# Norm gains and ln_mix: loaded as rows and spread by TensorE instead of by repeating transfers

### What does this kernel compute?

```python
def rms_norm(x, g):
    y = x * rsqrt(mean(x * x, axis=-1) + EPS)
    return y * g

h = rms_norm(x, ln_mix)                                # ln_mix: 1024
q, kv, gate, gq, gk, gv, gg, ga = split(h @ w_in)
q = rms_norm(q.reshape(B, T, 2, 4, 64), q_norm)        # q_norm: 64
k_n = rms_norm(kv[:, :, 0::2], k_norm[:, None, :])     # k_norm: 3 x 64
kc = einsum('bnckd,c->bnkd', kb, cmp_pos_w[0])         # cmp_pos_w: 2 x 32
log_a = log_sigmoid(ga @ w_a2 + b_a) / GLA_TAU         # w_a2: 16 x 256, b_a: 256
...
o_g = rms_norm(o_g, gla_norm) * silu(gg)               # gla_norm: 128
```

### What does the change do?

`ln_mix` is loaded as eight rows of 128 numbers, transposed by TensorE into a PSUM bank and copied by ScalarE. The three gains are loaded into one row of one partition; a matmul with a row of ones spreads them over 128 partitions, and VectorE copies or scales them out of PSUM. The loads of `cmp_pos_w`, `w_a2` and `b_a` keep their form and are issued by SyncE, behind the weights of the first column piece and ahead of token tile 2. ScalarE issues no transfer at the start any more.

```diff
--- before.py
+++ after.py
@@ -275,6 +275,7 @@
         log_a = [softening[:, 2 + n, :] for n in range(2)]
         past_window = sb("past_window", [P, 2, 2 * QUADRANT - PAGE_BLOCKS])
         pooled.append(sb("pooled1", [P, 2 * KV_HEADS * HD]))
+        gain_row, ln_rows = gained[0:1, :], squares[:KT, :P]
         squares_x = softening[:, :, :].rearrange("p a c -> p (a c)")
 
         x_landed = [sem(f"x_landed{n}") for n in range(2)]
@@ -283,6 +284,7 @@
         ln_landed = sem("ln_mix_landed")
         cleared = sem("consts_cleared")
         gain_ready = sem("gain_ready")
+        gains_landed = sem("gain_rows_landed")
         sq_x_ready = sem("sq_x_ready")
         rstd_x_ready = sem("rstd_x_ready")
         x_hi_ready = sem("x_hi_ready")
@@ -338,11 +340,13 @@
             c, i = STEPS[m]
             return [("z", i)] if c == WIN_GATE and i < PROMPT_TILES else []
 
-        order = [("x_T", 0, 0), ("x_T", 0, 1)]
+        order = [("ln_T",), ("x_T", 0, 0), ("x_T", 0, 1)]
         for m, (c, i) in enumerate(STEPS):
             if c == 0 and i + 1 < TILES:
                 order += [("x_T", i + 1, 0), ("x_T", i + 1, 1)]
             order += [("main", m)]
+            if m == 0:
+                order += [("gains",)]
             if m >= 2:
                 order += posts(m - 2)
             if m >= 3:
@@ -489,12 +493,22 @@
 
             load_x(0)
             load_w(0, 0)
-            sp.dma_start(ln_col[:, :], a["ln_mix"].rearrange("l (k p) -> p (l k)", p=P),
-                         allow_slow_non_contiguous=True).then_inc(ln_landed, 16)
+            sp.dma_start(ln_rows, a["ln_mix"].rearrange("l (k p) -> (l k) p", p=P)).then_inc(ln_landed, 16)
             load_w(0, 1)
             load_x(1)
             load_w(0, 2)
             load_w(0, 3)
+            for at, row in ((0, a["q_norm"]), (HD, a["k_norm"].rearrange("l s d -> l (s d)")),
+                            (4 * HD, a["gla_norm"])):
+                sp.dma_start(gain_row[:, at:at + row.shape[-1]], row).then_inc(gains_landed, 16)
+            sp.wait_ge(cleared, 1)
+            for which in range(2):
+                for j in range(P // CMP_BLOCK):
+                    sp.dma_start(cmp_w[j * CMP_BLOCK:(j + 1) * CMP_BLOCK, which, j:j + 1],
+                                 a["cmp_pos_w"][0, which].rearrange("(c a) -> c a", a=1),
+                                 allow_slow_non_contiguous=True).then_inc(consts_landed, 16)
+            sp.dma_start(w_a2[:, :], a["w_a2"][0]).then_inc(consts_landed, 16)
+            sp.dma_start(b_a[:, :], a["b_a"]).then_inc(consts_landed, 16)
             load_x(2)
             load_w(1, 0)
             for m, (c, i) in enumerate(STEPS):
@@ -540,7 +554,7 @@
             for n in range(2):
                 sp.wait_ge(pooled_stored[n], 16 * DEC_BATCH // 2)
 
-        CONSTS = 13
+        CONSTS = 10
 
         @block.gpsimd
         def _(pool):
@@ -568,6 +582,7 @@
                     x_rstd(i + 1)
                 if m == 3:
                     pool.wait_ge(consts_landed, 16 * CONSTS)
+                    pool.wait_ge(gain_ready, 1)
                     pool.wait_ge(window_ready, 1)
                     at = QUADRANT - PAGE_BLOCKS
                     nc.gpsimd.tensor_copy(past_window[:, :, at:at + PAGE_BLOCKS], cmp_w[:, :, :]).then_inc(
@@ -700,11 +715,21 @@
                                                 stop=(g == QUADRANT_PAGES - 1), skip_group_check=True)
                 last.then_inc(cmp_read, 1)
 
+            pe.wait_ge(ln_landed, 16)
+            ring.wait_free(pe, "ln_T")
+            nc.tensor.transpose(ring.bank("ln_T")[:, :KT], ln_rows, identity[:KT, :KT]).then_inc(
+                ring.is_filled("ln_T"), 1)
             turn_x(0)
             for m, (c, i) in enumerate(STEPS):
                 if c == 0 and i + 1 < TILES:
                     turn_x(i + 1)
                 main(m)
+                if m == 0:
+                    pe.wait_ge(gains_landed, 16 * 3)
+                    pe.wait_ge(cleared, 2)
+                    ring.wait_free(pe, "gains")
+                    nc.tensor.matmul(ring.bank("gains")[:, :4 * HD + DV], ones_row[:, :], gain_row[:, :4 * HD + DV],
+                                     start=True, stop=True).then_inc(ring.is_filled("gains"), 1)
                 for n in cmp_groups(m):
                     pool_pages(n)
                 if m == 2:
@@ -827,19 +852,10 @@
                 nc.scalar.activation(log_a[i % 2][:, :], log_a[i % 2][:, :], ACT.Ln, bias=1.0).then_inc(soft_step, 1)
 
             nc.scalar.preload_act_table_set("natural_log_exp_and_others")
-            act.wait_ge(cleared, 1)
-            for which in range(2):
-                for j in range(P // CMP_BLOCK):
-                    act.dma_start(cmp_w[j * CMP_BLOCK:(j + 1) * CMP_BLOCK, which, j:j + 1],
-                                  a["cmp_pos_w"][0, which].rearrange("(c a) -> c a", a=1),
-                                  allow_slow_non_contiguous=True).then_inc(consts_landed, 16)
-            act.dma_start(q_gain[:, :, :], a["q_norm"].rearrange("l (a d) -> l a d", a=1).to_broadcast(
-                [P, HEADS, HD])).then_inc(consts_landed, 16)
-            act.dma_start(k_gain[:, :, :], a["k_norm"].to_broadcast([P, 3, HD])).then_inc(consts_landed, 16)
-            act.dma_start(gla_gain[:, :], a["gla_norm"].to_broadcast([P, DV])).then_inc(consts_landed, 16)
-            act.dma_start(w_a2[:, :], a["w_a2"][0]).then_inc(consts_landed, 16)
-            act.dma_start(b_a[:, :], a["b_a"]).then_inc(consts_landed, 16)
-            act.wait_ge(ln_landed, 16)
+            ring.wait_filled(act, "ln_T")
+            nc.scalar.activation(ln_col[:, :], ring.bank("ln_T")[:, :KT], ACT.Copy).then_inc(
+                ring.is_evacuated("ln_T"), 1)
+            ring.wait_evacuated(act, "ln_T")
             take_x(0)
             for k in range(KT):
                 split_w(0, k)
@@ -984,8 +1000,13 @@
                 if m == 1:
                     dve.wait_ge(consts_landed, 16 * CONSTS)
                     dve.wait_ge(cleared, 2)
+                    ring.wait_filled(dve, "gains")
+                    bank = ring.bank("gains")
                     for h in range(HEADS):
-                        nc.vector.tensor_scalar(q_gain[:, h, :], q_gain[:, h, :], SCALE / SLOPES[h], None, ALU.mult)
+                        nc.vector.tensor_scalar(q_gain[:, h, :], bank[:, :HD], SCALE / SLOPES[h], None, ALU.mult)
+                    nc.vector.tensor_copy(k_gain[:, :, :].rearrange("p s d -> p (s d)"), bank[:, HD:4 * HD])
+                    nc.vector.tensor_copy(gla_gain[:, :], bank[:, 4 * HD:4 * HD + DV]).then_inc(
+                        ring.is_evacuated("gains"), 1)
                     nc.vector.tensor_copy(cmp_window[:, N_CMP - P // CMP_BLOCK:N_CMP], cmp_w[:, 1, :]).then_inc(
                         gain_ready, 1)
                     dve.wait_ge(gain_ready, 1)
```

### What did one profiled run look like?

The page is one execution under the profiler, slowest core; times in us unless marked ns, Lnnn a source line. Parts: engine busy times, 40 slices in busy tenths (PEclk is TensorE's granted clock), DMA queues, the critical chain, the costliest instruction groups (busy, mean ns, idle before and its releaser), DMA issues. The chain is left out here.

```text
span 1917.1 us, 32767 instructions
## 1 busy us (share of the span) xinstructions
PE 1766.8 (92%) x12023; PEld 1559.0 (81%) x12023; DVE 968.3 (51%) x1906; ACT 635.0 (33%) x1361; POOL 461.6 (24%) x439
## 2 busy tenths in 40 slices
PE   5999999979999995988598799999999998999998
PEld 4878777868888883555477699999999998999997
DVE  4744307158888872644255354444444445444443
ACT  3523313146666652444221111111111111444443
POOL 1411104021211104333101121111111111544543
PEclk8999999989999996999899899999999999999999
DMA  4358788422322006667533111111111102122120
GB/s 163 118 187 241 231 247 251 143 71 82 125 83 78 12 15 213 196 214 221 169 124 124 39 46 45 46 46 46 46 45 46 46 26 72 42 83 73 58 77 23
DMA packets 197344, 201.95 MB, mean 105 GB/s; under 512 B 20161, under 2 KB 175954, under 8 KB 197106
## 3 DMA queue, kind: packets, MB, share of 16 engines
q1 hardware_dynamic: 183808, 180.36, 30.3%
q10 hardware_dynamic: 10482, 11.00, 1.8%
q0 software_dynamic: 2944, 9.18, 1.5%
HBM read 164.30 MB, written 40.31 MB: 107 GB/s over the span
## 5 line engine op out<-in xcount | busy, mean ns | idle before, releaser
L3021 PE MATMUL up_bank<-normed_lo,gate_up_hi 128*128 128x384 f32 (+1 forms) x1056 | 346.0, 328 | 7.3 <-DVE gate_up_lo L3063 7.3
L3022 PE MATMUL up_bank<-normed_hi,gate_up_hi 128*128 128x384 f32 (+1 forms) x1056 | 345.8, 328 | 0.0
L3023 PE MATMUL up_bank<-normed_hi,gate_up_lo 128*128 128x384 f32 (+1 forms) x1056 | 345.8, 327 | 0.0
L3021 PEld LDWEIGHTS up_bank<-normed_lo,gate_up_hi 128*128 128x128 f32 x1056 | 198.6, 188 | 7.4 <-DVE gate_up_lo L3063 7.4
L3022 PEld LDWEIGHTS up_bank<-normed_hi,gate_up_hi 128*128 128x128 f32 x1056 | 198.6, 188 | 0.0
L3023 PEld LDWEIGHTS up_bank<-normed_hi,gate_up_lo 128*128 128x128 f32 x1056 | 198.6, 188 | 0.0
L3232 DVE TENSOR_TENSOR normed_lo<-hidden,normed_hi 128x1088 fp32r<-128x1088 f32 x89 | 116.5, 1316 | 151.3 <-ACT normed_hi L3166 151.3
L3057 POOL TENSOR_TENSOR gate_up_lo<-gate_up_raw,gate_up_hi 128x2048 fp32r<-128x2048 f32 x20 | 92.2, 4610 | 380.5 <-ACT gate_up_hi L3030 380.5
L3213 PE MATMUL down_bank<-normed_lo,normed_hi 128*128 128x384 f32 x528 | 174.3, 330 | 8.3 <-POOL normed_lo L3198 8.1
L3035 ACT ACTIVATE silu<-up_bank 128x384 f32<-128x384 f32 (+1 forms) x66 | 31.4, 475 | 450.9 <-PE up_bank L3023 450.9
L3198 POOL TENSOR_TENSOR normed_lo<-down_raw,normed_hi 128x256 fp32r<-128x256 f32 x88 | 135.9, 1548 | 184.1 <-ACT normed_hi L3174 184.1
(11 more groups left out here) (356 smaller groups left out, 3187.1 us busy)
## 6 DMA issues: line engine op xcount, KB each, us to landing
cmp_pages<-in_cache_nsa_kv SPq DMA_DIRECT2D x256, 128.0 KB, 2.4
pages<-in_cache_nsa_kv SPq DMA_DIRECT2D x256, 128.0 KB, 2.3
gate_up_raw<-in_w_gate SPq DMA_DIRECT2D x22, 512.0 KB, 3.9
gate_up_raw<-in_w_up SPq DMA_DIRECT2D x22, 512.0 KB, 5.2
down_raw<-in_w_down SPq DMA_DIRECT2D x8, 1408.0 KB, 5.9
w_in_raw<-in_w_in SPq DMA_DIRECT2D x20, 512.0 KB, 5.3
gla_in<-gla_in_rows SPq DMA_DIRECT2D x8, 896.0 KB, 4.6
gla_in_rows<-y SPq DMA_DIRECT2D x24, 256.0 KB, 2.7
```

The lines of the kernel that those rows point to most:

```text
L3021: nc.tensor.matmul(out, w_hi, x_lo, start=(k == 0), stop=False)
L3022: nc.tensor.matmul(out, w_hi, x_hi, start=False, stop=False)
L3023: last = nc.tensor.matmul(out, w_lo, x_hi, start=False, stop=(k == KT - 1))
```

### How fast was the old version?

| what | value |
|---|---|
| time, median of 3 runs | 1920.88 us (1920.64 to 1921.22) |
| the profiled execution, its own time | 1918.87 us |
| its span in the profile | 1917.1 us |
| its mean granted TensorE clock | 0.964 |
| TensorE busy, whole span | 1766.8 us (92%) |
| VectorE busy | 968.3 us (51%) |
| ScalarE busy | 635.0 us (33%) |
| GpSimd busy | 461.6 us (24%) |
| SyncE's DMA queue (q1) | 183808 packets, 180.36 MB |
| ScalarE's DMA queue (q10) | 10482 packets, 11.00 MB |

### What did the forecast say?

TensorE was taken to set the order in the projection stage's first fifty microseconds, so closing a hole there moves everything forward; 8.4 + 1.9 + 2.5 - 0.8 = 12.0 us gained, predicting 1908.9 us, between 1905.5 and 1914.5 us.

### Faster or slower?

Faster: a run takes 0.76% less time than it did.

| | before | after |
|---|---|---|
| time, median | 1920.76 us (1917.08 to 1921.22, 4 runs) | 1906.49 us (1905.38 to 1909.62, 4 runs) |
| the profiled execution, its own time | 1918.87 us (as above) | 1905.38 us |
| its span | 1917.1 us | 1903.6 us |
| its mean granted TensorE clock | 0.964 | 0.963 |

The ratio is 0.9924, with a 95% interval of 0.9906 to 0.9943: 14.3 us faster, where 12.0 us were forecast. The time before is now the median of four runs; the fourth took 1917.08 us.

What follows compares the result with a forecast made beforehand.

Steps and rivals of the forecast that it cites:

- The hole at the third tile: Start of the projection stage: TensorE's 8.43 us wait for the third token tile was to vanish, gaining 8.4 us.
- The slow stretch behind the hole: TensorE after that wait: 9.1 us between transpose sets against 7.2 us for the following tile; 1.9 us comes back.
- The start: Before the first product: ScalarE freed of issuing thirteen transfers, first tile waiting for ln_mix rows instead; estimated 2.5 us gained.
- The added work: New on TensorE: one small transpose and the product spreading the gains, 448 columns; about 0.8 us lost in all.
- SyncE's thirteen issues: They delay the third tile's issue by one to three microseconds, less than TensorE needs for the first tile's products.
- The way to the other side: Small transfers in SyncE's queue still hold the third tile; about 1924.7 us; slower by over 0.2% given 0.03.

### Why was the prediction right?

**Main cause.** The kernel became faster by 14.3 us (1920.76 to 1906.49 us, ratio 0.9924) because one of the replaced transfers, the one that repeated q_norm eight times in each of 128 partitions, no longer delays the third token tile. Before, it read the same 256 bytes of HBM 1024 times, and the tile issued after it landed after 19.2 us; in the changed kernel the tile landed after 4.1 us. The packet sizes in the trace show it: the 1024 pieces of 256 bytes moved from 10.4 to 28.0 us, and the first 4096-byte packet of the tile, issued at 12.41 us, moved only at 27.4 us; in the changed kernel the tile's first packet moved at 12.7 us. With that transfer alone cut to one copy per partition in the old kernel, the time was 1910.22 us (ratio 0.9936); with it alone put back into the changed kernel, 1919.23 us (0.9989 of the old kernel's); with a transfer of as many equally large pieces from 1024 different rows added in its stead, 1908.35 us (0.9931). So the time went with the repeated source.

**The hole at the third tile** was forecast to vanish, for 8.4 us. It did: TensorE's 8.43 us wait is gone.

**The slow stretch behind the hole** was forecast at 1.9 us. From the third tile's transposes to the fourth's took 9.12 us before and 6.45 us after: 2.67 us. The stretch from 30 to 35 us had a granted clock of 0.50 before, that is 1.2 GHz, after the engine had stood idle (stretch and its length, busy time of PE, PEld, DVE, ACT and POOL, then granted clock, DMA share, GB/s):

```profile
30.00:35.00 5.00, 3.36 (x12) 3.07 (x13) 1.35 (x2) 2.11 (x3) 0.00 (x0) 0.50 0.87 343
```

The mechanism was right and the size off: the 7.2 us that served as the measure of a fast tile were those of the next one, whose interval is 7.20 us after the change too (27.67 to 34.87 us), because there the transposes of q are added (1.03 us at 34.00 us). Like has to be compared with like: a tile with the same extra work.

**The start** was forecast to gain 2.5 us, an estimate without a sum behind it. The first product started at 12.72 us and not at 14.94 us: 2.22 us. That ScalarE was held by its issues was true (its first computation moved from 11.18 to 7.53 us), and so was the price at the other end, the wait of 7.0 us for the ln_mix rows. The sum left out that the first tile's 24 products also got shorter, 7.67 us and not 8.27 us, since more of them ran at 0.39 us instead of 0.63 us: 0.60 us. What made the slower ones slow is not shown: from 15 to 20 us the granted clock read 1.00 in both kernels. The start's gain was also not tied to taking the issues off ScalarE: in the old kernel with q_norm once per partition, where ScalarE still issued all thirteen, the first product started at 13.65 us and the fourth tile's transposes at 26.83 us, 0.84 us ahead of the changed kernel's.

**The added work** was forecast at 0.8 us; from the start of the product that spreads the gains to the next transposes is 0.83 us. That this fits so closely is in part luck: the forecast counted 448 columns for this product and the small transpose of the ln_mix rows together, and the trace has 384 (64 of q_norm, 192 of k_norm, 128 of gla_norm) and 8, which at the rate used, 0.426 us for 256, is 0.65 us. The small transpose of the ln_mix rows is not in the 0.83 us; it ran at 7.01 us, ahead of the first tile's.

**SyncE's thirteen issues** were to delay the third tile's issue by one to three microseconds. They did not: it was issued at 11.51 us, before at 12.41 us. The eight for `cmp_pos_w` took 4.03 us and the last of the thirteen began at 11.12 us; before, the third tile had to wait for ScalarE to square the first one, which it began only at 11.18 us. The step missed; its conclusion, that the issues cost TensorE nothing, stands.

**The sum**: 8.43 + 2.67 + 2.22 + 0.60 - 0.83 = 13.09 us, the distance by which the fourth tile moved (40.76 to 27.67 us). The span moved by 13.5 us, the median of the runs by 14.3 us; all three lie within the interval (0.9906 to 0.9943, which is 10.9 to 18.1 us).

**The way to the other side** was that the small transfers, put into SyncE's own queue, hold the third tile as before. With all thirteen in their old form issued by SyncE the time was 1921.75 us (1.0008) and the wait 12.4 us. So the danger was real, and the form of the transfers is what avoided it; moving them to another engine gave nothing in the time. The Trainium skill, "DMA: Bandwidth & Descriptors", section "Issuing engines are not separate DMA queues", says that transfers started by different engines run on the same 16 DMA engines and interleave; the trace agrees in part. From 12 to 18 us of the kernel before packets of both queues moved, 327 on SyncE's and 359 on ScalarE's; but from 19 to 27 us the token tile waiting on SyncE's queue moved none, and ScalarE's queue alone moved 533. The repeated gains held a tile on the other queue, and held it as well from SyncE's own.

**What was not seen**: the prediction took all three gains, and small pieces as such, for the cause. The k_norm and gla_norm repeats (128 pieces each) stayed when q_norm was loaded once per partition, and TensorE did not wait for the third tile. They were short, not fast: they went at about 79 pieces per microsecond, and the tile landed after 6.3 us where the whole change made it 4.1 us. The ln_mix part of the change did nothing measurable: with it alone the time was 1920.12 us (0.9997, 0.9981 to 1.0012), and with the gains alone 1909.14 us (0.9939), whose interval (0.9921 to 0.9957) overlaps that of the whole change. The same holds of q_norm once per partition alone (0.9919 to 0.9953): what the rest of the change adds to that is not resolved.

What stays open is where in the chip the repeated read is slow. A transfer confined to one DMA engine is not the answer: with the repeated q_norm put back into the changed kernel, its queue was busy for 35.1% of the sixteen engines' time from 12.6 to 12.8 us, and one engine is 6.25%. Later most of them stood idle (5.7% from 20 to 25 us in the kernel before). Whether they waited for the bytes, or for the packets to be made out of a source pattern that does not advance, no run tells apart; nor is it shown how the other queue's tile came to stand behind them.

### What carries over to other kernels?

Before spreading a small vector over partitions by a transfer with a repeated source, count how many times it reads the same bytes. Here the repeated pieces went at 61 to 79 per microsecond: 128 of them went unseen, and with 1024 the tile issued behind them landed 15 us later. Look for a large load whose time to landing is many times that of its fellows (19.2 us against a median of 3.7 us for the token tiles), and see what the queues moved meanwhile, on every engine's queue. The cheapest cure is to repeat once per partition and let the consumer reuse it; a product with a row of ones does the same with no repeated read at all.

### What did the hardware show that was not expected?

- 1024 pieces of 256 bytes from one source moved at about 61 per microsecond (305 packets from 20 to 25 us in the kernel before, 315 with SyncE as the issuer). As many from different rows moved in 1.6 us (12.1 to 13.7 us), about 640 per microsecond. At 256 bytes the Trainium skill, "DMA: Bandwidth & Descriptors", section "Why small descriptors are slow", puts the overhead of the bus at 27%. No run here measures that share; the pieces of the two runs have the same size, so the tenfold difference between them is not one of piece size.
- While the repeated read was under way, issuing itself stalled: single issues of SyncE took 5.71 and 5.48 us with all transfers on its queue, and one took 5.14 us in the kernel before, where ScalarE had issued the repeats. Before the repeated read began, SyncE's single issues for tiles and weights took 0.41 to 0.58 us in the kernel before.
- The 1024 single numbers of the ln_mix column, 4 bytes each from different addresses, did no visible harm: with the gains alone changed, the fourth tile started at 27.03 us, with the column replaced as well, and ten small transfers moved to SyncE, at 27.67 us.
